# Scale chunks loaded after the output projection, and the layer's sums taken tile by tile, in a two-layer hybrid diffusion step

## What was changed

- Two of the four scale chunks of layer 1 (section 1, chunks 2 and 3) and their sums move: the chunks from before the output projection to behind it, in place of two dummy matmuls; the sums from inside the projection to the fourth expert. Their rows get places of their own.
- x goes into the one-hot sums by TensorE for all three tiles in both layers. VectorE adds the gathered pair of tiles 0 and 1, sums these tiles, then does the same for tile 2; in the last layer it took all first halves before all second halves.
- The last output tile is scaled and stored in two halves.
- GpSimd loads block b + 4 behind the store of block b, where before it loaded block b + 6 ahead of that store.

```diff
--- before.py
+++ after.py
@@ -71,8 +71,8 @@
             order += [("z", l, n), rows[n]]
         order += [("g", l, n) for n in range(G_CHUNKS)]
         early = [("ada", l + 1, 1, c) for c in range(4)] if l + 1 < DEPTH else []
-        order += early[0:2] + [("br", l, s) for s in range(4)] + early[2:4] + [("out", l, s) for s in range(4)]
-        order += [("ada", l, 5, c) for c in range(4)]
+        order += early[0:2] + [("br", l, s) for s in range(4)] + [("out", l, s) for s in range(4)]
+        order += [("ada", l, 5, c) for c in (0, 1)] + early[2:4] + [("ada", l, 5, c) for c in (2, 3)]
         ahead = [("ada", l + 1, 0, c) for c in range(4)] if l + 1 < DEPTH else []
         order += ahead[0:3] + [("gate", l, 0), ("up", l, 0)] + ahead[3:4]
         for e in range(1, N_EXP):
@@ -540,14 +540,18 @@
 
             return sec == 5 or (l > 0 and sec < 2)
 
-        MOVED_ROW = {(1, 1): 2, (0, 5): 4, (1, 0): 6, (1, 5): 8}
+        MOVED_ROW = {(1, 1): 3, (0, 5): 4, (1, 0): 6, (1, 5): 8}
         ADA_ROW = {}
         for item in ORDER:
             if item[0] == "ada" and item[3] == 3 and not moved(*item[1:3]):
                 ADA_ROW[item[1:3]] = 2 * (len(ADA_ROW) + 1)
-        MODS = [("pair", p) for p in range(4)] + [(0, 2), (0, 3), (0, 4), (1, 1), (1, 0), (1, 2), (1, 3), (1, 4)]
+        MODS = [("pair", p) for p in range(4)] + [(0, 2), (0, 3), (0, 4), (1, 0), (1, 1), (1, 2), (1, 3), (1, 4)]
         TURNED = [one for one in MODS if one[1] != 2 or one[0] == "pair"]
         MROW = {0: 0, 1: 0, 2: 0, 3: 1, 4: 0, 5: 1}
+
+        def summed_rows(l, sec):
+
+            return kcT[:, 0:2, :].rearrange("p n c -> p (n c)") if (l, sec) == (1, 0) else mod_rows
 
         def modulated(l, which):
 
@@ -583,6 +587,12 @@
             if c == 0:
                 return tile_turned(k, 0)
             return ps[:, 2 + k // 2, k % 2 * 256:k % 2 * 256 + 256]
+
+        def rows(l, sec, c0, c1):
+
+            if (l, sec) == (1, 1):
+                return kd[:, :, :].rearrange("p n c -> p (n c)")[:, c0:c1]
+            return mrow[:, row_of(l, sec) + c0:row_of(l, sec) + c1]
 
         def row_of(l, sec):
 
@@ -639,7 +649,7 @@
 
 
         BY_PARITY = (2, 3)
-        IN_PRODUCTS = ((1, 2), (1, 2))
+        IN_PRODUCTS = ((0, 1, 2), (0, 1, 2))
 
         block = ctx.enter_context(nc.Block())
 
@@ -728,8 +738,10 @@
             sp.wait_ge(fin_ready, 1)
             sp.dma_start(out["y_prompt"][0], xn[:, 0, :]).then_inc(x_loaded, 16)
             sp.wait_ge(fin_ready, 3)
-            sp.dma_start(out["y_sample"][0][P:2 * P, :], xn[:, 2, :]).then_inc(x_loaded, 16)
-            sp.wait_ge(x_loaded, 80)
+            sp.dma_start(out["y_sample"][0][P:2 * P, 0:D // 2], xn[:, 2, 0:D // 2]).then_inc(x_loaded, 16)
+            sp.wait_ge(fin_ready, 4)
+            sp.dma_start(out["y_sample"][0][P:2 * P, D // 2:D], xn[:, 2, D // 2:D]).then_inc(x_loaded, 16)
+            sp.wait_ge(x_loaded, 96)
 
 
 
@@ -750,10 +762,10 @@
                     if sec == 0 and c:
                         pe.wait_ge(ada_row, c + 1)
                 elif moved(l, sec) and c % 2 == 0:
-                    if sec != 1 or c:
+                    if (l, sec, c) in ((0, 5, 0), (1, 1, 2)):
+                        pe.wait_ge(moved_row, 1)
+                    elif sec != 1:
                         pe.wait_ge(moved_row, MOVED_ROW[l, sec] - 2 + c // 2)
-                    if (l, sec, c) == (0, 5, 0):
-                        pe.wait_ge(mod_ready, MODS.index((1, 1)) + 1)
                 elif c % 2 == 0:
                     pe.wait_ge(ada_row, ADA_ROW[l, sec] - 1 + c // 2)
                 loaded(item)
@@ -767,14 +779,14 @@
 
                 m = MODS.index((l, sec))
                 if moved(l, sec):
-                    pe.wait_ge(moved_row, MOVED_ROW[l, sec])
+                    pe.wait_ge(moved_row, MOVED_ROW[l, 0])
                 else:
                     pe.wait_ge(ada_row, ADA_ROW[l, sec] + 1)
                 if m:
                     pe.wait_ge(mod_ready, m)
                 for j in range(4):
                     mm = pe.matmul(ps[32 * j:32 * j + 32, 7, 0:256], group32[:, :],
-                                   mrow[:, row_of(l, sec) + 256 * j:row_of(l, sec) + 256 * (j + 1)],
+                                   rows(l, sec, 256 * j, 256 * (j + 1)),
                                    start=True, stop=True, tile_position=(0, 32 * j))
                 mm.then_inc(mod_sum, 1)
 
@@ -782,7 +794,7 @@
 
                 pe.wait_ge(mod_rows_ready, TURNED.index((l, sec)) + 1)
                 for b in range(2):
-                    mm = pe.transpose(ps[:, 7, b * P:(b + 1) * P], mod_rows[:, b * P:(b + 1) * P], ident)
+                    mm = pe.transpose(ps[:, 7, b * P:(b + 1) * P], summed_rows(l, sec)[:, b * P:(b + 1) * P], ident)
                 mm.then_inc(mod_psum, 1)
 
             def broadcast_moe_gate(l, n):
@@ -1160,9 +1172,6 @@
                         mm.then_inc(quarter_done if q < 3 else chunk_done, 1)
 
 
-                if l + 1 < DEPTH:
-                    ada_chunk(l + 1, 1, 2)
-                    ada_chunk(l + 1, 1, 3)
                 for s in range(4):
                     for q in range(4):
                         k = 4 * (s % 2) + q
@@ -1179,17 +1188,19 @@
                             if s == 3 and q == 3 and t < TILES - 1:
                                 mm.then_inc(out_tile, 1)
                         mm.then_inc(quarter_done if q < 3 else chunk_done, 1)
-                        if l + 1 < DEPTH and (s, q) == (2, 1):
-                            mod_sums(l + 1, 1)
-                        if l + 1 < DEPTH and (s, q) == (3, 0):
-                            mod_columns(l + 1, 1)
 
 
                 pe.wait_ge(late_loaded, l * LATE_L + LATE_L)
                 ada_chunk(l, 5, 0)
                 ada_chunk(l, 5, 1)
-                keep_clock(6, 2)
+                if l + 1 < DEPTH:
+                    ada_chunk(l + 1, 1, 2)
+                    ada_chunk(l + 1, 1, 3)
+                else:
+                    keep_clock(6, 2)
                 norm_transposes(l, 1)
+                if l + 1 < DEPTH:
+                    pe.wait_ge(moved_row, MOVED_ROW[l + 1, 1])
 
 
                 pe.wait_ge(rw_padded, l + 1)
@@ -1344,13 +1355,15 @@
                 extra = pe.value_load(extra_i[0:1, 0:1], min_val=0, max_val=EXTRA)
                 for e in range(1, N_EXP):
                     gate_up(e)
-                    if e == 1 and l + 1 < DEPTH:
-                        mod_sums(l + 1, 0)
+                    if e in (1, 3) and l + 1 < DEPTH:
+                        if e == 3:
+                            pe.wait_ge(y_second, blocks(l, 1) + 2)
+                        mod_sums(l + 1, e // 2)
                     if e + 1 < N_EXP:
                         inputs_turned(e + 1)
                     down(e - 1)
-                    if e == 1 and l + 1 < DEPTH:
-                        mod_columns(l + 1, 0)
+                    if e in (1, 3) and l + 1 < DEPTH:
+                        mod_columns(l + 1, e // 2)
                 def onto_itself(t, half):
 
                     pe.matmul(ps[:, 2 * t + half, :], ident, x[:, t, half * 512:(half + 1) * 512], start=False, stop=False)
@@ -1488,7 +1501,7 @@
                 def mod_row_copy(ll, sec):
 
                     dve.wait_ge(mod_sum, MODS.index((ll, sec)) + 1)
-                    dve.tensor_copy(mod_rows, ps[:, 7, 0:256]).then_inc(mod_rows_ready, 1)
+                    dve.tensor_copy(summed_rows(ll, sec), ps[:, 7, 0:256]).then_inc(mod_rows_ready, 1)
 
                 def modulation(ll, sec):
 
@@ -1950,10 +1963,6 @@
                             lo_quarter(dve, l, "out", s, q)
                         if s == 2 and q % 2 == 1:
                             x_update(q // 2)
-                    if s == 2 and l + 1 < DEPTH:
-                        mod_row_copy(l + 1, 1)
-                if l + 1 < DEPTH:
-                    modulation(l + 1, 1)
                 for t in range(TILES):
                     x_tile(t)
 
@@ -2194,11 +2203,11 @@
                     activated(e)
                     inputs_copied(e + 1)
                     activation_low(e)
-                    if e == 1 and l + 1 < DEPTH:
-                        mod_row_copy(l + 1, 0)
+                    if e in (1, 3) and l + 1 < DEPTH:
+                        mod_row_copy(l + 1, e // 2)
                     output_copied(e - 1)
-                    if e == 1 and l + 1 < DEPTH:
-                        modulation(l + 1, 0)
+                    if e in (1, 3) and l + 1 < DEPTH:
+                        modulation(l + 1, e // 2)
                     if e == 3:
                         linked()
                         spread_made()
@@ -2253,39 +2262,35 @@
                     other = yg[:, 0, t, cols] if t in IN_PRODUCTS[l] else x[:, t, cols]
                     return dve.tensor_tensor(x[:, t, cols], other, ps[:, 2 * t + half, :], ALU.add)
 
+                def rows_summed(t):
+
+                    if t in IN_PRODUCTS[l]:
```

(59 more changed lines are left out.)

## The program it belongs to

```python
def layer(x, mod, p):                            # once for the context, once for the latents
    sh1, sc1, g1, sh2, sc2, g2 = mod             # silu(cond) @ ada_w + ada_b, split in 6
    h = _rms(x, p["norm1_g"]) * (1 + sc1) + sh1
    z = h @ p["w_in"]                            # then three kinds of attention on its parts
    x = x + g1 * _merge_branches(..., p)         # (sum of gated branches) @ w_out
    h2 = _rms(x, p["norm2_g"]) * (1 + sc2) + sh2
    return x + g2 * _hier_moe(h2, p)             # 16 experts, 2 of them for each token
# after both layers: y = _rms(x, final_norm_g)
```

## The kernel as it stood

| | before |
|---|---|
| median of 3 runs | 1148.36 us (1146.9 to 1148.57) |
| profiled execution, its own time | 1150.64 us |
| span of its trace | 1148.7 us |
| TensorE matmul busy | 1074.0 us (93%) |
| VectorE busy | 677.6 us (59%) |
| ScalarE busy | 437.0 us (38%) |
| GpSimd busy | 195.3 us (17%) |
| bytes moved | 267.03 MB, mean 232 GB/s |

### Profiler output for the unedited kernel

One profiled execution on the slowest core, in us unless ns is written; L12 is line 12 of the kernel. 1 busy time (PEld: TensorE's weight loads), 2 busy tenths in 40 slices (PEclk: granted clock), 3 DMA queues, 4 the chain that ended last, 5 costly groups with the idle time before them and its releaser, 6 DMA issues.

```text
span 1148.7 us, 23634 instructions
## 1 busy us (share of the span) xinstructions
PE 1074.0 (93%) x9841; PEld 891.5 (78%) x9841; DVE 677.6 (59%) x1465; ACT 437.0 (38%) x940; POOL 195.3 (17%) x232
## 2 busy tenths in 40 slices
PE   4999999999998999999989999999999998999994
PEld 2677778889996678878857677788999886888782
DVE  3534555655475557767683336655455857686676
ACT  4343245543433423333342233565234433332331
POOL 0021160001021131221121112300010301432103
PEclk9999999999999999999999999999999999999998
DMA  9989999222457589999756998611243367899965
GB/s 322 353 220 231 243 296 334 76 69 84 141 190 280 184 303 345 381 367 368 289 185 201 243 240 244 175 54 58 79 128 128 118 249 262 301 357 371 374 269 184
DMA packets 136751, 267.03 MB, mean 232 GB/s; under 512 B 9990, under 2 KB 92086, under 8 KB 128448
## 3 DMA queue, kind: packets, MB, share of 16 engines
q1 hardware_dynamic: 119280, 220.18, 55.9%
q0 software_dynamic: 16608, 43.13, 13.5%
q10 hardware_dynamic: 752, 2.15, 0.5%
HBM read 249.76 MB, written 26.76 MB: 241 GB/s over the span
## 4 chain that ended last, share of the span: by engine, by line
PE 70%; DMA 16%; DVE 7%; ACT 3%; issue 2%; POOL 1%; SPq 0%; DVEq 0%; POOLq 0%; ACTq 0%
PE ps L1035 17%; PE ps L830 16%; PE ps L1259 8%; PE ps L1158 6%; DMA biasT<-in_w_down 6%; PE ps L1313 4%; PE ps L1176 4%; DMA arena<-in_w_down 4%; PE ps L762 3%; DMA ring<-in_w_in 2%; PE ps L979 2%; PE ps L1019 2%; PE ps L1001 2%; DMA ring<-in_w_out 1%; DMA arena<-in_ada_w 1%
## 5 line engine op out<-in xcount | busy, mean ns | idle before, releaser
L637 DVE TENSOR_TENSOR w_lo<-ring,w_hi 128x512 fp32r<-128x512 f32 x128 | 87.6, 690 | 141.1 <-ACT w_hi L627 141.1
L627 ACT ACTIVATE w_hi<-ring 128x512 fp32r<-128x512 f32 x128 | 80.0, 630 | 205.9 <-PE ps L830 139.8
L634 DVE TENSOR_TENSOR w_lo<-ring,w_hi 128x512 fp32r<-128x512 f32 x128 | 88.4, 692 | 106.9 <-ACT w_hi L625 106.9
L1035 PE MATMUL ps<-h_hi,w_hi 128*128 128x384 f32 x384 | 134.5, 350 | 4.7 <-ACT arena L2497 4.7
L625 ACT ACTIVATE w_hi<-ring 128x512 fp32r<-128x512 f32 x128 | 80.3, 629 | 144.6 <-PE ps L1035 104.4
L1035 PE MATMUL ps<-h_lo,w_hi 128*128 128x384 f32 x384 | 129.3, 337 | 0.0
L1035 PE MATMUL ps<-h_hi,w_lo 128*128 128x384 f32 x384 | 129.2, 336 | 0.0
L830 PE MATMUL ps<-w_hi,h_hi 128*128 128x512 f32 x288 | 116.3, 404 | 7.1 <-DVE w_lo L637 3.9
L830 PE MATMUL ps<-w_lo,h_hi 128*128 128x512 f32 x288 | 113.2, 393 | 0.0
L830 PE MATMUL ps<-w_hi,h_lo 128*128 128x512 f32 x288 | 112.9, 392 | 0.0
L1259 PEld LDWEIGHTS ps<-arena,ring 128*64 128x64 f32 x1920 | 80.1, 137 | 5.7 <-issue 5.7
(11 more groups left out here) (354 smaller groups left out, 2153.5 us busy)
## 6 DMA issues: line engine op xcount, KB each, us to landing
ring<-in_w_in SPq DMA_DIRECT2D x48, 1024.0 KB, 6.6
ring<-in_ada_w SPq DMA_DIRECT2D x38, 1024.0 KB, 10.0
ring<-in_w_down SPq DMA_DIRECT2D x18, 1024.0 KB, 17.8
ring<-in_w_up SPq DMA_DIRECT2D x16, 1024.0 KB, 18.0
ring<-in_w_gate SPq DMA_DIRECT2D x14, 1024.0 KB, 19.1
arena<-in_w_gate SPq DMA_DIRECT2D x10, 1024.0 KB, 16.6
ring<-in_w_out SPq DMA_DIRECT2D x8, 1024.0 KB, 5.1
arena<-in_w_up SPq DMA_DIRECT2D x8, 1024.0 KB, 17.1
```

The source lines that it names most:

```text
L627: eng.activation(w_hi[:, q % 2], ring[:, slot, 2 * q:2 * q + 2, :], ACT.Copy).then_inc(whi_ready, 1)
L634: eng.tensor_tensor(gate_weights(w_lo, q), ring[:, SLOT[seg, l, c], k0:k0 + 4, j * P:(j + 1) * P], gate_weights(w_hi, q).bitcast(F32), ALU ...
L637: eng.tensor_tensor(w_lo[:, q % 2], ring[:, SLOT[seg, l, c], 2 * q:2 * q + 2, :], w_hi[:, q % 2].bitcast(F32), ALU.subtract).then_inc(wlo_ ...
L1035: mm = pe.matmul(ps[:, bank, 0:TOK], gate_weights(wx, q)[:, kk, :], hx[:, k, :], start=(k == 0 and n == 0), stop=(k == KT - 1 and n == 2))
```

## Measured

Change in run time: -0.35%.

The kernel took 1145.17 us (median of 20 runs, 1140.86 to 1150.78), beside 1149.24 us (20 runs, 1145.91 to 1154.8) for the kernel before: ratio 0.9965, 95% interval 0.995 to 0.998, so 4.0 us faster (2.3 to 5.7). The profiled execution took 1144.87 us with a span of 1143.1 us.

What follows compares the result with a forecast made beforehand. Each place was held bound by something else: layer 0's projection by chunk slots and load order, experts by full DMA engines, sums by TensorE and VectorE. -7.6 + 0.7 + 1.0 + 0.8 - 1.2 = -5.3 us, 1143.1 us, range 1138.5 to 1149.5.

Steps and rivals of the forecast that it cites:

- -7.6 + 0.7 + 1.0 = -5.9 us: Scale chunks: shorter layer 0 projection -7.6 us, second chunk loaded late +0.7, earlier expert start partly lost +1.0.
- -0.4 us on the sums: Sums of x: +0.8 us at the first layer's end, -1.2 us at the second's.
- The projection of layer 0 wins 7.6 us: Layer 0 output projection: freeing four branch-weight slots removes its third chunk's wait (4.31 us idle), about -7.6 us.
- The two windows that the forecast compared: Same output-projection stretch in both layers: 42.0 us in layer 0, 34.1 us in layer 1, giving about -7.6 us.
- The second scale chunk, loaded only after the projection's last chunk, costs 0.7 us: Before layer 0's norm: scale chunks replace a dummy matmul; the second loads after the projection's last chunk, +0.7 us.
- The experts, whose DMA engines are full, take back 1.0 us: Experts from 476 us: DMA full at 373 GB/s, so later-loaded bytes eat part of the earlier start, +1 us.
- Four more matmul records of x cost 0.8 us at the first layer's end: Sums: four more records put 1.8 us on TensorE; VectorE's saved additions mostly waited anyway; +0.8 us at first layer's end.
- At the end the order by tiles and the halved store give 1.2 us: Second layer's end: tiles finished one by one and a store in halves give back 1.2 us.
- Gathers issued later could cost up to 0.4 us per block: Strongest way to slower: gathers behind the store four blocks earlier; some 24 waits of 0.4 us give 1153 us; slower 0.11.

## Review

### Why the total came out near the forecast while its parts did not

The forecast was 1143.1 us, 5.3 us faster, with a range of 1138.5 to 1149.5; measured were 1145.17 us and 4.0 us. It put nearly all of that on the scale chunks (-7.6 + 0.7 + 1.0 = -5.9 us), -0.4 us on the sums and nothing on the gathers. The runs put it elsewhere.

**The main cause of the measured gain, as far as the runs tell, is the part with the layer's sums.** Built alone into the kernel before it gave a ratio of 0.9971 (0.9952 to 0.999), 3.3 us, and it is the only part that is told from nothing alone: the scale chunks alone gave 0.999 (0.9974 to 1.0006), 1.2 us, the gathers alone 0.9991 (0.9973 to 1.0009), 1.0 us. Taking the change out part by part agrees: 0.9987 without the sums, 0.9975 without the scale chunks, 0.9974 without the gathers, beside 0.9965 with all. If the parts are taken to add up, all seven ratios, weighted by their intervals, give -2.5 us for the sums, -0.9 us for the scale chunks and -0.6 us for the gathers, each within 1.3 us. So the sums did win time. That they won more than the scale chunks is the likelier reading and not a sure one: the two differ by 1.6 us, give or take 2.0 us.

The trace shows the place of a part of it. At the end of layer 1, VectorE's timeline before, and then after:

```profile
1133.14 1.23 DVE L2247 TENSOR_TENSOR arena<-arena 128x1024 f32<-128x1024 f32 x1 [2.01 <-DMA arena<-scratch_ys,slot_i]
1134.40 0.69 DVE L2254 TENSOR_TENSOR x<-x,ps 128x512 f32<-128x512 f32 x1
...
1141.13 1.28 DVE L2287 SCALAR_TENSOR_TENSOR work<-x,rstd,biasT 128x1024 f32<-128x1024 f32 x1 [0.72 <-POOL rstd L2686]
1143.13 1.28 DVE L2287 SCALAR_TENSOR_TENSOR work<-x,rstd,biasT 128x1024 f32<-128x1024 f32 x1 [0.71 <-POOL rstd L2686]
```

```profile
1128.80 0.69 DVE L2263 TENSOR_TENSOR x<-arena,ps 128x512 f32<-128x512 f32 x1 [0.87 <-PE ps L1379]
1130.10 1.88 DVE L2263 TENSOR_TENSOR x<-arena,ps 128x512 f32<-128x512 f32 x3 [0.60 <-PE ps L1379]
1131.89 1.22 DVE L2256 TENSOR_TENSOR arena<-arena 128x1024 f32<-128x1024 f32 x1
1133.15 1.28 DVE L2263 TENSOR_TENSOR x<-arena,ps 128x512 f32<-128x512 f32 x2
1134.52 2.48 DVE L2292 SCALAR_TENSOR_TENSOR work<-x,rstd,biasT 128x1024 f32<-128x1024 f32 x2
1137.44 1.41 DVE L2292 SCALAR_TENSOR_TENSOR work<-x,rstd,biasT 128x512 f32<-128x512 f32 x2 [0.44 <-POOL rstd L2690]
```

Before, the first sum of x stood behind the third tile's pair, and that waited 2.01 us for the last gather. After, four half sums are done before the third pair is taken, and it waits for nothing. Ten kernels were profiled: these two, and eight with a part of the change put in alone, taken out, or with the chunks in another order. In all five profiles with the new sums the stretch from the last expert's products to the end took 26.3 to 26.4 us; in the five without them 26.7 to 29.7 us, 27.8 on average. In each of those five the third pair waited for its gather, and the end came 15.6 us behind the pair's start, so the last gather set the end.

Yet the last sum did not come sooner: counted from the last expert's products it ended after 17.7 us in all five profiles with the new sums, and after 16.0 to 19.0 us, 17.1 on average, in the five without. What became shorter stands behind it. From the end of the last sum to the end of the last scaling (x times rstd and the norm's weights) it took 6.3 us before and 4.4 us after. Before, all tiles were summed at about the same time, and VectorE waited for GpSimd's rstd ahead of each of the three scalings; after, the first two tiles are summed early, and their scalings follow the last sum at once. The halved store gave little by itself: from the last scaling to the end 4.3 us before and 4.2 us after.

The end is thus worth 1.4 us, of which 0.5 us or more go back at the end of layer 0; the part as a whole gave 2.5 to 3.3 us. Where the rest lies no profile showed. The profile with the sums alone is of the slowest of its 12 executions (1152.15 us, their median 1147.8), and stretches in which the change alters no product differ by more than what is sought: over the ten profiles 345.0 to 352.4 us up to the end of layer 0's branch products, and 310.7 to 315.2 us from layer 1's first product to the end of its branch products. Whether the matmuls of x or the order by tiles made the rest was not tried one by one.

Step by step:

- *The projection of layer 0 wins 7.6 us because its chunks no longer stand behind the scale chunks and the expert chunks.* Held: 43.07 to 35.43 us, 7.64 us, in every profile with the scale chunks moved (35.4 to 35.5 us). The two windows that the forecast compared, 42.0 and 34.1 us, differ by 7.9 us and end short of the two projections; these took 43.07 and 35.48 us in the kernel before, 7.59 us apart.
- *The second scale chunk, loaded only after the projection's last chunk, costs 0.7 us.* This is the step that failed: it cost 4.1 to 4.2 us (4.55 to 8.76 us between the projection and the norm's transposes). The chain of waits after shows the load taking 6.81 us from its issue at the projection's end, while TensorE had 2.80 us of other work:

```profile
384.46 6.81 DMA ring<-in_ada_w
391.27 0.04 issue
391.32 1.94 PE ps L774 x16
```

  With the chunks put so that none in front of the norm waited, the ratio fell from 0.9965 to 0.9928, and from 0.999 to 0.9969 with the scale chunks alone. The Trainium skill, page "DMA: Bandwidth & Descriptors", section "Bandwidth", gives 6.15 us for a transfer of 1 MB that GpSimd issues. The 6.81 us from issue to landing are of that size; other chunks of 1 MB on the same queue, those of the output projection, landed after a median of 5.1 us. Here the measured 6.81 us counts.
- *The experts, whose DMA engines are full, take back 1.0 us.* Not settled: with the scale chunks alone the stage from the second to the last block of tokens took 0.2 us more and the stretch ahead of it 0.3 us more, but two profiles with the same code in that stage differ by 1.6 us (129.71 and 131.31 us). What was not foreseen is the clock: with the scale chunks alone, behind the wait of 4.05 us, TensorE was granted 0.50, its level of 1.2 GHz, and the router (from the norm's transposes to the first gather product) took 1.5 us more. Three of the four profiles with that wait show 1.4 to 1.7 us more in the router; in the kernel after it was 0.3 us, with a granted clock of 0.83. So with the scale chunks alone 7.6 us became 1.5 us at the last block (211.29 to 209.82 us from the branch products).
- *Four more matmul records of x cost 0.8 us at the first layer's end.* In sign, yes: from the last expert to the next layer's first product it took 26.4 us in three of the five profiles with the new sums, beside 26.0 us before (26.0 to 27.1 us in the five profiles without them), but 27.8 and 29.7 us in the other two, where the gathers of the rows were late: in the profile after, GpSimd waited 8.07 us for the last store before it issued them, and 6.46 us in the other. With the sums as before, two profiles with waits of 6.92 and 7.09 us took only 26.8 and 27.1 us. The new order leans harder on these gathers: its first sum stands behind the rows of two tiles, four gathers, where it stood behind those of one.
- *At the end the order by tiles and the halved store give 1.2 us.* 1.1 us in the two profiles (27.49 to 26.36 us), 1.4 us over ten. As a whole the part with the sums was mis-sized: -0.4 us was forecast and -3.3 us (-5.5 to -1.1) measured alone.
- *Gathers issued later could cost up to 0.4 us per block; nothing was counted for them.* The danger did not come. TensorE's waits for gathers rose from 1.0 to 5.1 us in all, but the weights came sooner: 13.8 us from issue to landing for the down weights, where it was 17.8 us. The later gathers made that: in the five profiles with them the median was 13.8 to 16.4 us, in the five without 17.6 to 18.8 us. What it is worth stays open, as the part alone came out at -1.0 us with an interval that holds zero. The Trainium skill, page "DMA: Bandwidth & Descriptors", section "Queues, rings and completion order", says that a DMA engine takes turns between the queues that it has work for; fewer early gathers would then leave the weights more turns. The landing times agree with it; that turns between queues are what shortened them was not isolated.

So the sum fell near the measured time by luck, because errors cancelled: the scale chunks kept 1.2 us where 5.9 were forecast, and the sums brought 3.3 us where 0.4 were.

### What to carry to other kernels

When a chunk is moved behind a stage, find the slot that it now takes and when that slot comes free: a load issued at the end of the stage lands one whole load time later, here 6.8 us, and whatever stands in order behind it waits. A stretch that becomes shorter in the trace is not yet time won; follow the gain from mark to mark, and build each part of the change alone, as parts that look small may carry the result. Sums that need late data should not stand ahead of sums that need none of it: tiles that are summed early can be finished early, and less is left behind the last one.

### What the runs showed of the hardware

With the scale chunks alone a wait of 4.05 us cost TensorE more than the wait: the granted clock was 0.68 in the 4 us with the wait, 0.50 in the 4 us behind it and 1.00 in the same stretch of the run without it, and 24 transposes took 4.66 us instead of 2.81 us. The cost varies: in the kernel after, behind a wait of 4.16 us, the clock was 0.83 and the same transposes took 3.38 us.

GpSimd's scaling of 128x1 elements took 0.18 us in the timeline before while VectorE was idle, and 1.27 us there while VectorE ran an operation with two tensor inputs in SBUF:

```profile
1139.13 1.28 DVE L2287 SCALAR_TENSOR_TENSOR work<-x,rstd,biasT 128x1024 f32<-128x1024 f32 x1 [1.05 <-POOL rstd L2686]
1139.19 1.27 POOL L2685 TENSOR_SCALAR msq<-ssq 128x1 f32<-128x1 f32 x1 [0.20 <-ACT work L2339]
```

It ends within 0.1 us of VectorE's operation. In the timeline after it took 1.10 us beside a pair sum, which has both inputs in SBUF, and 0.19 us beside a half sum, which has one of them in PSUM. The Trainium skill, page "SBUF — State Buffer", section "SBUF: two separate sides", calls the port pair that the two share an exclusive lock held for the whole instruction; these rows agree. Before, two such operations (1.27 and 1.28 us) stood between the scalings of the tiles at the end, each behind the scaling that held it up.
